# Turning gathered token rows in a mixture of experts: TensorE with an identity, or VectorE in 32 by 32 pieces

## What was changed

- GpSimd fetches the rows of a group (all but group 0) with four indirect DMAs, each of 128 pieces of 1 KB: the q-th DMA puts, on partition 32 x + s, quarter x of the row of slot 32 q + s. VectorE then turns the 128 by 1024 tile with one transpose in 32 by 32 blocks, straight into xT.
- `route` makes the list of quarters: the list of tokens, spread to all partitions by four more matmuls with tiles taken from the identity, times four, plus the number of the quarter. Group 0 is still gathered as whole rows and turned by TensorE.
- The eight transposes of each later group on TensorE, and their two PSUM copies on ScalarE, are gone. Nothing stands any more between the transposes of the gated products and the down products.
- The down products of a group leave PSUM by one ScalarE copy of 1024 columns in place of a ScalarE and a VectorE copy of 512.
- GpSimd waits for `x_kept` of VectorE's turn before it overwrites a row buffer.

```diff
+def gather_quarters(pool, c, w, slot_quarter, j):
+    quarters = c.x1.rearrange("t (r d) -> (t r) d", r=CT)
+    for x in range(CT):
+        pool.indirect_dma_start(w.rows[:, j % 2, x * QD:(x + 1) * QD], None, quarters,
+                                bass.IndirectOffsetOnAxis(ap=slot_quarter[:, x, j:j + 1], axis=0)).then_inc(w.x_loaded[j % 2], 16)
...
                 pool.wait_ge(slots_known, 1)
-                for j in range(2):
-                    gather_rows(pool, c, w, slot_tok, j)
+                gather_first_rows(pool, c, w, first_tok)
+                pool.wait_ge(quarters_known, 1)
+                gather_quarters(pool, c, w, slot_quarter, 1)
...
+                for x in range(CT):
+                    m = nc.tensor.matmul(pquarter[:, x * NBLK:(x + 1) * NBLK], pick_tile[:, x].rearrange("p r s -> p (r s)"), slotf, start=True, stop=True)
+                m.then_inc(quarters_full, 1)
...
-                    pool.wait_ge(x_turned, 2 * j - 2)
-                    gather_rows(pool, c, w, slot_tok, j)
+                    pool.wait_ge(x_kept, j)
+                    gather_quarters(pool, c, w, slot_quarter, j)
...
                     up(b, s, e)
                     for k in range(2):
                         turn_hidden(s - 1, k)
-                    if turns is not None:
-                        for h in range(2):
-                            turn(1 - b, turns, s + 1, h)
                     down(s - 1, earlier)
...
                     silu(b, s)
                     if more:
-                        keep_x(s + 1)
                         copy_gate_up(after)
                     keep_y(i, 1 - b, s - 1)
...
-                    nc.scalar.copy(y[:, b, 512:D], pY[1][:]).then_inc(y_kept[1], 1)
+                    nc.scalar.copy(y[:, b, :], pY[:].rearrange("p h d -> p (h d)")).then_inc(y_kept, 1)
...
+                def turn(slot, landed, j):
+
+                    dve.wait_ge(gu_full, CT * j + CT)
+                    dve.wait_ge(w.x_loaded[slot], landed)
+                    nc.vector.transpose(xT[:].rearrange("p k (x s) -> p k x s", x=CT),
+                                        xg[:, slot, :].rearrange("p (x f k) -> p k x f", x=CT, k=KD)).then_inc(x_kept, 1)
...
                     for k in range(2):
                         keep_hidden(s - 1, k)
+                    if more:
+                        turn(1 - b, landed, s + 1)
                     for k in range(2):
                         gated(b, s, k)
                     if more:
-
-                        dve.wait_ge(gu_full, CT * s + 2 * CT)
                         copy_gate_up(s + 1, after)
-                    keep_y(i, 1 - b, s - 1)
```

More of the change, by code:

```diff
@@ L3044 @@
 SURE = -(-2 * TT // P)
+QD = D // CT
 class Weights:
@@ L3072, in gather_pair, with gather_first_rows @@
         pool.indirect_dma_start(pair_of(w, t)[0:n, a, :], None, c.yb, bass.IndirectOffsetOnAxis(ap=place[0:n, a, t:t + 1], axis=0)).then_inc(w.ye_loaded[t % YS], 16)
-def gather_rows(pool, c, w, slot_tok, j):
-    pool.indirect_dma_start(w.rows[:, j % 2, :], None, c.x1, bass.IndirectOffsetOnAxis(ap=slot_tok[:, j:j + 1], axis=0)).then_inc(w.x_loaded[j % 2], 16)
+def gather_first_rows(pool, c, w, first_tok):
+    pool.indirect_dma_start(w.rows[:, 0, :], None, c.x1, bass.IndirectOffsetOnAxis(ap=first_tok[:, 0:1], axis=0)).then_inc(w.x_loaded[0], 16)
+def gather_quarters(pool, c, w, slot_quarter, j):
[3 more added lines that the diff above has]
+                                bass.IndirectOffsetOnAxis(ap=slot_quarter[:, x, j:j + 1], axis=0)).then_inc(w.x_loaded[j % 2], 16)
 def load_residual(q, c, last, t):
@@ L3096, in load_down, with route @@
     q.dma_start(w.d[:, bass.ds(slot, 1)], src[:, bass.ds(e, 1)]).then_inc(w.d_loaded[slot], 16)
-def route(nc, c, logits, pk, gate, place, slot_tok, tables, last, w):
+def route(nc, c, logits, pk, gate, place, slots, tables, last, w):
     expert_of, groups_before = tables
+    first_tok, slot_quarter = slots
     BF16 = mybir.dt.bfloat16
@@ L3125, in route @@
         col = ph.sb("col_of", [P, NTL, COLS], F32R)
+        pick_tile = c.late[:, 0:CT * P].rearrange("p (x r s) -> p x r s", x=CT, r=CT)
+        slotf, quarter_of = c.late[:, CT * P:CT * P + NBLK], c.late[:, CT * P + NBLK:CT * P + NBLK + 1]
         all_sum, last_sum, first_rank, last_rank = (ph.ps(n, [P, 512]) for n in ("all_sum", "last_sum", "first_rank", "last_rank"))
-        pe_row, pslot = ph.ps("row", [P, 512]), ph.ps("slot", [P, 512])
+        pe_row, pslot, pquarter = ph.ps("row", [P, 512]), ph.ps("slot", [P, 512]), ph.ps("quarter", [P, 512])
         made, below_made, e_ready, e_done, m_ready, sums_full, rank_full, exc_ready, row_full, places_ready, col_used, slots_full, slots_known, s_chain = (
@@ L3130, in route @@
                                 "places_ready", "col_used", "slots_full", "slots_known", "chain"))
+        tiles_made, slots_kept, quarters_full, quarters_known = (ph.sem(n) for n in ("tiles_made", "slots_kept", "quarters_full", "quarters_known"))
         parts = ((0, NTL // 2), (NTL // 2, NTL))
@@ L3148, in _ @@
                 nc.gpsimd.tensor_copy(below[:], square).then_inc(below_made, 1)
+                for x in range(CT):
+                    one = c.ident[:, x * HB:(x + 1) * HB].rearrange("p (r s) -> p r s", r=1)
+                    nc.gpsimd.tensor_copy(pick_tile[:, x], one.to_broadcast([P, CT, HB])).then_inc(tiles_made, 1)
+                    pool.wait_ge(tiles_made, 2 * x + 1)
+                    nc.gpsimd.memset(quarter_of[x * HB:(x + 1) * HB], float(CT * MIDDLE + x)).then_inc(tiles_made, 1)
+                    pool.wait_ge(tiles_made, 2 * x + 2)
                 pool.wait_ge(slots_known, 1)
-                for j in range(2):
-                    gather_rows(pool, c, w, slot_tok, j)
+                gather_first_rows(pool, c, w, first_tok)
+                pool.wait_ge(quarters_known, 1)
+                gather_quarters(pool, c, w, slot_quarter, 1)
             @block.scalar
@@ L3184, in _ @@
                         m.then_inc(slots_full if a and h else col_used, 1)
+                pe.wait_ge(tiles_made, 2 * CT)
+                pe.wait_ge(slots_kept, 1)
+                for x in range(CT):
+                    m = nc.tensor.matmul(pquarter[:, x * NBLK:(x + 1) * NBLK], pick_tile[:, x].rearrange("p r s -> p (r s)"), slotf, start=True, stop=True)
+                m.then_inc(quarters_full, 1)
             @block.vector
@@ L3252, in _, with experts @@
                 dve.wait_ge(slots_full, 1)
-                nc.vector.tensor_scalar(slot_tok[:], pslot[:, 0:NBLK], float(MIDDLE), None, ALU.add).then_inc(slots_known, 1)
-def experts(nc, c, slot_tok, tables, place, last, w):
+                nc.vector.tensor_scalar(first_tok[:], pslot[:, 0:1], float(MIDDLE), None, ALU.add).then_inc(slots_known, 1)
+                nc.vector.tensor_copy(slotf, pslot[:, 0:NBLK]).then_inc(slots_kept, 1)
+                dve.wait_ge(tiles_made, 2 * CT)
+                dve.wait_ge(quarters_full, 1)
+                nc.vector.tensor_scalar(slot_quarter[:].rearrange("p x j -> p (x j)"), pquarter[:, 0:CT * NBLK], float(CT), quarter_of,
+                                        ALU.mult, ALU.add).then_inc(quarters_known, 1)
+def experts(nc, c, slot_quarter, tables, place, last, w):
     expert_of, groups_before = tables
@@ L3264, in experts @@
         hh = ph.sb("hh", [P, F])
-        hT = ph.sb("hT", [P, 2, P])
         y = ph.sb("y", [P, 2, D])
@@ L3268, in experts @@
         wide = 2 * KD * F
+        hT = [c.shared[:, wide:wide + P], c.early[:, 4 * D:4 * D + P]]
         gu_of = [None] + [m.rearrange("p (g k f) -> p g k f", g=2, k=KD) for m in (c.shared[:, 0:wide], c.late[:, 0:wide], c.late[:, wide:2 * wide])]
@@ L3273, in experts @@
         pH = [ph.ps(f"H{k}", [P, 512]) for k in range(2)]
-        pY = [ph.ps(f"Y{i}", [P, 512]) for i in range(2)]
+        pY = ph.ps("Y", [P, 2, 512])
         x_turned, x_kept, gu_full, sg_done, h_done, h_turned, h_kept, y_full, seen, seen_pool, gu_landed, d_landed = (
             ph.sem(n) for n in ("x_turned", "x_kept", "gu_full", "sg_done", "h_done", "h_turned", "h_kept", "y_full", "seen", "seen_pool", "gu_landed", "d_landed"))
-        y_kept = [ph.sem(f"y_kept{i}") for i in range(2)]
+        y_kept = ph.sem("y_kept")
         gu_kept, d_kept = ([None] + [ph.sem(f"{n}{x}") for x in range(1, CT)] for n in ("gu_kept", "d_kept"))
@@ L3317, in _ @@
                         load_residual(sp, c, last, t)
-                sp.wait_ge(x_turned, 2 * NBLK)
+                sp.wait_ge(x_kept, NBLK + 1)
                 sp.dma_start(w.rows[:, 0, :], c.inp["ln2_g"].to_broadcast([P, D])).then_inc(w.affine_loaded, 16)
@@ L3347, in _, with turn_first @@
                 pe.sem_inc(y_full, 2 * CT)
[L3349 to L3355, removed]
+                def turn_first():
+                    pe.wait_ge(w.x_loaded[0], 16)
+                    for h in range(2):
+                        for k in range(4):
```

(61 more changed lines are left out.)

## What the kernel has to compute

```python
def expert_block(args):
    xblk, e = args                                   # rows of tokens that chose expert e
    h = jax.nn.silu(xblk @ w_gate[e]) * (xblk @ w_up[e])   # 1024 -> 256, twice
    return h @ w_down[e]                             # 256 -> 1024

yb = lax.map(expert_block, (xb, blk_exp))
y = yb[dest] * sg[:, None]                           # gate weights, summed per token
```

## The kernel as it stood

| | before |
| --- | --- |
| time, median of three runs | 2895.44 us (2890.38 to 2895.97) |
| time of the profiled execution | 2890.06 us |
| its span | 2888.4 us |
| granted TensorE clock, mean of the span | 0.965 |
| PE busy | 2666.3 us (92%) |
| DVE (VectorE) busy | 1927.7 us (67%) |
| ACT (ScalarE) busy | 1571.4 us (54%) |
| POOL (GpSimd) busy | 711.1 us (25%) |
| DMA | 415.57 MB in 239756 packets, mean 144 GB/s |

### Its profile

One profiled execution on the slowest core, in us unless ns is written; L12 is line 12 of the kernel. 1 busy time (PEld: TensorE's weight loads), 2 busy tenths in 40 slices (PEclk: granted clock), 3 DMA queues, 4 the chain that ended last, 5 costly groups with the idle time before them and its releaser, 6 DMA issues. The chain is left out here.

```text
span 2888.4 us, 47636 instructions
## 1 busy us (share of the span) xinstructions
PE 2666.3 (92%) x16571; PEld 1710.3 (59%) x16572; DVE 1927.7 (67%) x3024; ACT 1571.4 (54%) x2680; POOL 711.1 (25%) x918
## 2 busy tenths in 40 slices
PE   8999999999999899988878887999989599999988
PEld 6767888968999545555455655555545443333333
DVE  4977933867993487687876636564443676677758
ACT  2135887834776557867858656411000165566646
POOL 3422333323333102302413312112230011011125
PEclk9999999999999999999999999999999699999999
DMA  3312433222444322201100327744551487877857
GB/s 118 116 47 71 153 90 109 76 52 77 141 139 128 129 74 87 89 8 40 46 8 12 111 82 245 236 163 149 175 186 52 190 330 283 334 282 279 346 210 292
DMA packets 239756, 415.57 MB, mean 144 GB/s; under 512 B 29316, under 2 KB 155020, under 8 KB 230618
## 3 DMA queue, kind: packets, MB, share of 16 engines
q1 hardware_dynamic: 176978, 252.38, 26.5%
q0 software_dynamic: 24192, 85.88, 8.6%
q10 hardware_dynamic: 38416, 75.08, 7.0%
HBM read 319.93 MB, written 97.44 MB: 145 GB/s over the span
## 5 line engine op out<-in xcount | busy, mean ns | idle before, releaser
L553 PE MATMUL p_ps_acc<-p_x_hi,p_w_hi 128*128 128x352 f32 (+2 forms) x1480 | 529.2, 358 | 2.1 <-DVE p_x_lo L859 2.1
L553 PE MATMUL p_ps_acc<-p_x_lo,p_w_hi 128*128 128x352 f32 (+2 forms) x1480 | 518.9, 351 | 0.0
L553 PE MATMUL p_ps_acc<-p_x_hi,p_w_lo 128*128 128x352 f32 (+2 forms) x1480 | 518.6, 350 | 0.0
L900 DVE SCALAR_TENSOR_TENSOR g_shared<-g_late,p_taps,g_shared 128x1024 f32<-128x1024 f32 x360 | 435.2, 1236 | 8.5
L553 PEld LDWEIGHTS p_ps_acc<-p_x_hi,p_w_hi 128*128 128x128 f32 (+1 forms) x1480 | 276.3, 187 | 62.9 <-issue 26.0
L3370 PE MATMUL e_ps_G<-g_late,e_xT 128*32 128x512 f32 x1312 | 291.6, 594 | 1.5 <-issue 1.2
L3370 PE MATMUL e_ps_G<-l_wgu,e_xT 128*32 x656 | 290.4, 595 | 2.2 <-ACT e_xT L3440 2.1
L553 PEld LDWEIGHTS p_ps_acc<-p_x_lo,p_w_hi 128*128 128x128 f32 (+1 forms) x1480 | 276.5, 187 | 26.7 <-issue 0.5
L553 PEld LDWEIGHTS p_ps_acc<-p_x_hi,p_w_lo 128*128 128x128 f32 (+1 forms) x1480 | 276.1, 187 | 27.2
L3370 PE MATMUL e_ps_G<-g_shared,e_xT 128*32 128x512 f32 x656 | 290.1, 594 | 0.1
L476 POOL CAST p_w_hi<-g_late 128x1024 fp32r<-128x1024 f32 x74 | 96.8, 1307 | 604.5 <-PE p_ps_acc L553 585.5
(11 more groups left out here) (619 smaller groups left out, 5582.7 us busy)
## 6 DMA issues: line engine op xcount, KB each, us to landing
g_late<-in_w_in_dram SPq DMA_DIRECT2D x72, 512.0 KB, 4.3
l_wgu<-in_w_gate_dram SPq DMA_DIRECT2D x32, 1024.0 KB, 12.8
l_wgu<-in_w_up_dram SPq DMA_DIRECT2D x32, 1024.0 KB, 15.1
l_wd<-in_w_down_dram SPq DMA_DIRECT2D x30, 1024.0 KB, 11.4
yb<-e_y ACTq DMA_DIRECT2D x41, 512.0 KB
featT<-p_stage ACTq DMA_DIRECT2D x28, 528.0 KB
featT<-p_stage ACTq DMA_DIRECT2D x28, 512.0 KB
g_late<-featT SPq DMA_DIRECT2D x54, 256.0 KB, 3.7
```

The costliest lines, as they stand in the source:

```text
L553: m = nc.tensor.matmul(acc[slot][tb][0:rows, 0:width], wp[:, slot, k, 0:rows], xp[:, k, at], start=(k == 0 and i == 0), stop=(k == KD - 1 ...
L900: ch.mark(nc.vector.scalar_tensor_tensor(dst, src, wt, dst, ALU.mult, ALU.add))
```

## A guess before measuring

TensorE was taken to set the pace amid the experts; 16 us gained less 6, 4 and 1.5 made it 4 to 5 us faster than 2895.4, about 2890 us, range 2872 to 2922 us.

## On the chip

New time over old: 1.0121, so slower.

The changed kernel took 2927.85 us (median of seven runs, 2922.56 to 2937.39) against 2892.46 us for the kernel before (eight runs): 1.0121 times as long, 95% interval 1.0104 to 1.0137, or 35 us slower.

The account below looks back on a forecast made before the run.

Parts of the forecast that it names:

- Four gathers a group cost next to nothing inside the experts, 1 us for smaller pieces: Expert steps: 1 KB pieces add a little to busy DMA engines, so late weights cost perhaps 1 us more.
- The issues ahead of the experts cost 4 us: Before the experts: GpSimd issues five gathers and not two, behind a few small operations, so they start 4 us later.
- TensorE gets back 0.4 us a step of the 1.04 us of row transposes: Expert steps on TensorE: the transposes partly cover the wait for gated products; 0.4 us a step returns, 16 us over 39.
- The turn makes the weight copies later, and that costs 0.15 us a step, 6 us: VectorE in expert steps: the turn precedes eight weight copies; slack absorbs part of the delay, leaving 0.15 us a step, 6 us.
- The turn takes about 1.2 us: VectorE's turn in each expert step: about 1.2 us, the price of another VectorE pass over 128 by 1024.
- A turn of 2.2 us would make the weight copies late in every step and bring 2925 us: Strongest opposing case: strided source, weight copies about 0.9 us late, 30 us or more lost over 39 steps; slower overall: 0.32.
- The last result costs some 0.4 us more: End of the experts: the last result leaves by one longer copy, some 0.4 us.

## Afterwards

### Why the prediction was wrong

The main cause of the outcome is that the change makes GpSimd issue four indirect DMAs for each group in place of one. With one issue put back and VectorE's turn kept, the kernel took 2894.3 us in place of 2927.9 (before: 2892.0 to 2892.5); with the gather of the kernel before split into four issues of 32 rows and TensorE still turning the rows, it took 2917.5 against 2895.7 us. While a run of such issues lasts, TensorE now and then takes one matmul in 0.70 to 0.73 us in place of four in 0.43. How much the four issues cost also hangs on the turn: with a turn of 2.10, 1.23 and 0.68 us (the last a plain copy) the kernel took 2927.9, 2907.4 (a single run) and 2915.7 us.

- **Four gathers a group cost next to nothing inside the experts, 1 us for smaller pieces.** This is the step that failed. The prediction counted GpSimd's issues only ahead of the experts; what the issues do to TensorE amid the experts stood in the sum at nothing. The runs show 28 us: from the first group's gate and up products to the last group's it took 520.4 us with four issues a group and 492.1 with one. They are a stop of 0.73 us in most steps (gate and up 7.49 us, 7.13 with one issue), a long step of 28.1 us where row gathers run into the gathers of result pairs (17.5 with one issue), and two steps of 15 us in which eight gathers came in a row, after GpSimd had been held for 8 us by one issue. The size of the pieces did no harm: with whole rows in four issues the kernel was slower still, 2942.3 us.
- **The issues ahead of the experts cost 4 us.** Measured: 34.1 us from the routing's first matmul to the first gate and up product in place of 29.8, so 4.3. Right.
- **TensorE gets back 0.4 us a step of the 1.04 us of row transposes.** Too much: the wait for the gated products is longer than the 0.8 us that was read from one step. That reading counted one VectorE copy of 0.29 us; there are two, 0.49 us together, and the second ends 0.96 us after the transposes start (median). The down products start 0.99 to 1.10 us after the transposes, before 1.25, so 0.2 us a step, and with one issue and a plain copy for the turn the whole step was 11.53 us against 11.69. Over 39 steps that is 6 to 8 us, not 16.
- **The turn makes the weight copies later, and that costs 0.15 us a step, 6 us.** With one issue a group the step was 11.68 us with the turn of 2.10 and 11.53 with a copy of 0.68, so 0.15. That the size came out is luck, as it was meant for a turn of 1.2 us.
- **The turn takes about 1.2 us.** It took 2.10 us. Without the stride the same transpose took 1.23 us, so the estimate held for a source read in order and missed the stride of eight values. SBUF, by the Trainium skill's page "SBUF — State Buffer", section "Door 1: The DMA port swizzle", is read in lines of 16 bytes, and a float32 pattern that steps over more than four values pays for each new line; the 2.10 and 1.23 us agree with that.
- **A turn of 2.2 us would make the weight copies late in every step and bring 2925 us.** The turn was that long and the time was near that, but by luck, not for that reason. With the turn of 2.10 us and one issue a group the kernel took 2894.3 us, and the second of the weight copies ended 0.1 us after TensorE's first load of gate and up (median), not 0.9. Before, it ended 1.14 us ahead of that load, and VectorE had stood idle for another 0.7 us in front of the copies, which the prediction did not count. Two lines of a step of the kernel before, its copies of the gated products and the first weight copy:

```profile
2615.32 0.49 DVE L3529 COPY e_hT<-e_ps_H 128x128 f32<-128x128 f32 x2 [2.31 <-PE e_ps_H L3379]
...
2616.93 0.69 DVE L3535 COPY g_shared<-l_wgu 128x1024 f32 x1 [0.73 <-ACTq L3449]
```

  With a copy of 0.68 us in place of the turn and four issues it still took 2915.7. By itself, with one issue, the long turn costs about 5 us (2894.3 against 2888.9, ten runs each; the intervals of their ratios overlap a little).
- **The last result costs some 0.4 us more.** Right for the copy: from the last down product to the issue of the store it took 1.25 us, before 0.87. But the part from the last group's gate and up products to the end grew by 6.0 us, and by 4.6 to 6.3 in all runs with the change, also with one issue. 2.5 us of it are the last down products and 2.9 us the first sums of the result pairs, both at a lower clock for a time (below).

The measured time lies above the range of 2872 to 2922 us, and a change for the better was held likelier than one for the worse.

### What to carry to other kernels

An idle engine is not a free one: before work is moved to it, ask what its instructions do to the engine that sets the pace, and try them alone in the old kernel, as the gather split in four was here (22 us). Four indirect DMAs for the bytes of one can cost far more than their issue time. And before an operation is taken off the pacing engine, look at what waits behind it: here the row transposes, 1.04 us, covered a wait, and only 0.2 us came back.

### What the runs showed of the hardware

- Indirect DMA issues on GpSimd in an unbroken run go together with stops of TensorE of 0.70 to 0.73 us each, about the sum of one matmul's 0.59 us and one load's 0.11. Single issues, as in the kernel before, showed none in the usual steps. The path between the two engines is not known.
- In the changed kernel VectorE's weight copies in which a GpSimd issue for 128 partitions ended took 0.81 us in place of 0.68 (136 of 139); with issues for 32 partitions they were not longer (mean 0.70 us). In the kernel before only 4 of 39 such copies were longer, and there the issues themselves took 1.31 us (median) in place of 0.94 to 1.02. The Trainium skill's page "Trainium Architecture — The Big Picture", section "What this means for kernel authors", says that among the engines only VectorE and GpSimd contend for SBUF, over a port that they share. The longer copies agree with it; TensorE's stops are not that, since they stayed (gate and up 7.97 us) where the copies were no longer.
- After a wait of about 4 us for the last gated products TensorE ran the last down products at the lower of its two levels (granted 0.50, 1.2 GHz), in the changed kernel but not in the one before, where the granted clock was 1.00 after a wait as long. The windows of the trace of the changed kernel, and then the one of the down products in the kernel before (columns: window, its length, then busy us and instructions of PE, PEld, DVE, ACT and POOL, granted clock, DMA share, GB/s):

```profile
2834.00:2835.70 1.70, 0.00 (x0) 0.00 (x0) 1.20 (x3) 0.33 (x1) 0.00 (x0) 0.52 1.02 407
2835.70:2838.20 2.50, 2.48 (x12) 0.60 (x16) 0.00 (x0) 0.00 (x0) 0.00 (x0) 0.50 0.16 61
2838.20:2841.90 3.70, 3.70 (x24) 0.76 (x16) 0.00 (x0) 0.00 (x0) 0.00 (x0) 0.64 0.00 0
```

```profile
2805.40:2809.40 4.00, 3.64 (x32) 0.97 (x32) 0.69 (x1) 0.05 (x1) 0.00 (x0) 1.00 0.15 62
```

  The 32 matmuls took 6.2 us there and 3.6 us before. They took 5.2 us in the kernel before with its gather split in four, so VectorE's turn is not needed for it. The first 32 matmuls of the sums of result pairs behind them took 17.1 to 17.4 us in the six traces with the single copy of the last result and 14.3 in the two without. In the changed kernel the granted clock was 0.50 for their first 5.8 us, after a wait of 3.3 us; in the kernel before it was 1.00, after a wait of 2.9 us. That this wait is what brings the lower level there is not shown.
- One indirect DMA issue could hold GpSimd for 7.7 to 8.0 us in place of 1 (three times in the trace of the changed kernel, and three times in the one with one gather, where GpSimd had the time to spare).
